# Moving the difference attention's first units into the projection of two layers

**Trace summary.** The page is one execution under the profiler, slowest core; times in us unless marked ns, Lnnn a source line. Parts: engine busy times, 40 slices in busy tenths (PEclk is TensorE's granted clock), DMA queues, the critical chain, the costliest instruction groups (busy, mean ns, idle before and its releaser), DMA issues.

```text
span 2109.1 us, 26253 instructions
## 1 busy us (share of the span) xinstructions
PE 2022.2 (96%) x9511; PEld 1659.9 (79%) x9516; DVE 1642.2 (78%) x2014; ACT 1342.5 (64%) x1862; POOL 66.0 (3%) x103
## 2 busy tenths in 40 slices
PE   8978999997899999999999999999999999999998
PEld 7756788885678888888888888888877887787886
DVE  5777777786769999999999999999986655556554
ACT  4354444445548888888888888888865445655443
POOL 0000000000000000000000000000000000000000
PEclk8988999998999999999999999999999999999999
DMA  9923588681159999999999999999985554424551
GB/s 397 376 80 135 196 313 312 259 305 66 63 213 386 371 384 372 385 372 388 375 377 389 369 386 365 386 372 389 411 331 219 181 194 152 154 78 160 180 193 47
DMA packets 83528, 584.16 MB, mean 277 GB/s; under 512 B 9440, under 2 KB 10080, under 8 KB 15184
## 3 DMA queue, kind: packets, MB, share of 16 engines
q1 hardware_dynamic: 71264, 516.98, 63.5%
q0 software_dynamic: 9696, 59.15, 7.4%
q10 hardware_dynamic: 2448, 6.42, 0.9%
HBM read 576.75 MB, written 5.77 MB: 276 GB/s over the span
## 4 chain that ended last, share of the span: by engine, by line
PE 88%; DVE 7%; DMA 2%; ACT 2%; issue 1%; POOL 0%; ACTq 0%; DVEq 0%
PE ps L677 27%; PE ps L653 17%; PE ps L655 17%; PE ps L654 17%; DMA Z<-in_ada 2%; PE ps L973 1%; PE ps L1167 1%; PE ps L935 1%; PE ps L783 1%; PE ps L598 1%; DVE ps L2319 1%; DVE xt_words L2348 1%; PE ps L709 1%; PE ps L950 1%; DVE weights_low L2087 0%
## 5 line engine op out<-in xcount | busy, mean ns | idle before, releaser
L2652 DVE TENSOR_TENSOR weights_low<-ring,weights_high 128x1024 fp32r<-128x1024 f32 x668 | 794.3, 1223 | 50.6 <-ACT weights_high L1762 41.8
L1762 ACT ACTIVATE weights_high<-ring 128x1024 fp32r<-128x1024 f32 x668 | 705.0, 1060 | 79.1 <-PE ps L655 64.2
L1371 ACT ACTIVATE weights_high<-ring 128x1024 fp32r<-128x1024 f32 x298 | 314.0, 1059 | 295.9 <-PE ps L677 206.4
L2087 DVE TENSOR_TENSOR weights_low<-ring,weights_high 128x1024 fp32r<-128x1024 f32 x298 | 361.8, 1223 | 166.3 <-ACT weights_high L1371 164.3
L653 PE MATMUL ps<-weights_high,xt_high 128*128 128x512 f32 x932 | 374.5, 402 | 2.3 <-DVE xt_low L2669 1.2
L655 PE MATMUL ps<-weights_high,xt_low 128*128 128x512 f32 x932 | 364.5, 391 | 0.0
L654 PE MATMUL ps<-weights_low,xt_high 128*128 128x512 f32 x932 | 363.7, 390 | 0.0
L653 PE MATMUL ps<-weights_high,hT_high 128*128 128x512 f32 x688 | 268.9, 391 | 1.2 <-DVE hT_low L2662 1.2
L655 PE MATMUL ps<-weights_high,hT_low 128*128 128x512 f32 x688 | 267.8, 389 | 0.0
L654 PE MATMUL ps<-weights_low,hT_high 128*128 128x512 f32 x688 | 267.7, 389 | 0.0
L677 PE MATMUL ps<-weights_high,xt_high 128*128 128x512 f32 x900 | 253.2, 404 | 0.9 <-ACT xt_high L1390 0.9
(11 more groups left out here) (300 smaller groups left out, 1585.8 us busy)
## 6 DMA issues: line engine op xcount, KB each, us to landing
ring<-in_stream SPq DMA_DIRECT2D x483, 1024.0 KB, 5.6
Z<-in_ada POOLq DMA_DIRECT2D x40, 1024.0 KB, 6.8
Z<-in_ada SPq DMA_DIRECT2D x4, 1024.0 KB, 11.4
result_store<-arena POOLq DMA_DIRECT2D x7, 512.0 KB, 7.7
ring<-in_ada SPq DMA_DIRECT2D x2, 1024.0 KB, 18.4
arena<-in_ada SPq DMA_DIRECT2D x2, 1024.0 KB, 25.4
Z<-in_dil POOLq DMA_DIRECT2D x1, 2048.0 KB, 9.8
Z<-in_na POOLq DMA_DIRECT2D x1, 2048.0 KB, 11.8
```

The costliest lines, as they stand in the source:

```text
L1371: act.activation(WH[:, p % SPLITS, :], ring[:, chunk % RING, half * PIECE:(half + 1) * PIECE], ACT.Copy).then_inc(hi_ready, 1)
L1762: act.activation(WH[:, slot, :], raw, ACT.Copy).then_inc(m["hi_ready"], 1)
L2087: nc.vector.tensor_tensor(WL[:, p % SPLITS, :], ring[:, chunk % RING, half * PIECE:(half + 1) * PIECE], WH[:, p % SPLITS, :].bitcast(F32), ...
L2652: nc.vector.tensor_tensor(WL[:, slot, :], raw, WH[:, slot, :].bitcast(F32), ALU.subtract).then_inc(m["lo_ready"], 1)
```

**Starting point.**

- median of 3 runs: 2108.95 us (2106.79 to 2110.9)
- profiled execution: 2110.77 us, its span 2109.1 us
- PE busy: 2022.2 us (96%)
- DVE busy: 1642.2 us (78%)
- ACT busy: 1342.5 us (64%)
- mean granted TensorE clock: 0.977
- projection and attention of layer 0: about 48 to 188 us
- projection and attention of layer 1: about 422 to 564 us

**Task.**

```python
hn = adaln(x, mix_norm_g[l], sh_m, sc_m)
(a_q, a_k, a_v, b_qd, b_kvd, b_kr, c_q, c_k, c_v,
 c_qi, c_ki, c_wi, d_q, d_k, d_v) = jnp.split(hn @ w_in[l], IN_SPLITS, axis=-1)
o_a = diff_attention(a_q, a_k, a_v, diff_lambda[l], diff_norm_g[l], l)
o_b = latent_attention(b_qd, b_kvd, b_kr, ...)
o_c = indexed_sparse_attention(c_q, c_k, c_v, c_qi, c_ki, c_wi)
o_d = chunk_band_attention(d_q, d_k, d_v, band_rel_bias[l])
y = jnp.concatenate([o_a, o_b, o_c, o_d], axis=-1) @ w_out[l]
x = x + g_m * y
```

```python
logits = einsum('bqhcd,bshcd->bchqs', qb, k) * scale + bias      # ALiBi, masked by chunks of 64
p = softmax(logits)
p = p[:, 0] - lam * p[:, 1]
o = einsum('bhqs,bshe->bqhe', p, v)                              # then rmsnorm per head
```

**Modification.** The A units' queries and keys are turned, scored, and (for the first block) biased and exponentiated during the projection of both first layers. `QK["A"]` and two sets of probabilities (`first_PR`, used by A00, A01, I00 and I01) move into the accumulators' buffer Z, whose first 2048 words are free then; the first units' sums get `first_den`. The fills A0 and A1 go to banks 0 and 1 instead of 7. PE does the fills behind piece 8 (q 2, pair 0), scores A00 and A01 behind pieces 12 and 13, A10 and A11 behind pieces 21 and 22. ACT copies the fills behind the high half of piece 12, does the probabilities of A00 and A01 behind those of pieces 20 and 21, and the latent squares (and in layer 0 the lambdas' exponential) ahead of the last `copy_out`. DVE does the biases A00 and A01 behind the low halves of pieces 16 and 18, and behind the last piece bias A10, the request of the latent roots, bias A11, the latent norm, the lambdas (layer 0) and combine(0), all ahead of `prepare_index`. The order of units becomes A00 A01 A10 A11 I00 I01 I10 I11 in SCORED and WEIGHED, and the lists of the attention are rearranged up to the fill D0 and the bias of B00; what follows stays.

```diff
@@ -156,9 +156,9 @@
-SCORED = Order("A00 A01 I00 I01 A10 A11 I10 I11 B00 B10 D00 D10 C00 C10", "N00 N10 N01 N11 L00 L10 L01 L11")
+SCORED = Order("A00 A01 A10 A11 I00 I01 I10 I11 B00 B10 D00 D10 C00 C10", "N00 N10 N01 N11 L00 L10 L01 L11")
 BIASED = Order("A00 A01 A10 A11 B00 B10 D00 D10 C00 C10", "N00 N10 N01 N11 L00 L10 L01 L11")
-WEIGHED = Order("A00 A01 I00 I01 A10 A11 I10 I11 B00 B10 D00 D10 C00 C10", "N00 N10 N01 N11 L00 L10 L01 L11")
+WEIGHED = Order("A00 A01 A10 A11 I00 I01 I10 I11 B00 B10 D00 D10 C00 C10", "N00 N10 N01 N11 L00 L10 L01 L11")
 TURNED = Order("A01 A11 B00 B10 D00 D10 C00 C10", "N00 N10 N01 N11 L00 L10 L01 L11")
...
@@ -266,12 +266,14 @@
         flag = sb("flag", [1, 1], I32)
+        first_den = sb("first_den", [P, 2, 4])
         ps = ctx.enter_context(nc.psum_tensor("ps", [P, 8, 512], F32))
-        QK = {"A": arena[:, 0:1024], "B": arena[:, 0:2048], "latent": arena[:, 1024:1792], "C": arena[:, 2048:3584],
+        QK = {"A": Z[:, 0:D], "B": arena[:, 0:2048], "latent": arena[:, 1024:1792], "C": arena[:, 2048:3584],
               "D": xt_words[:, 2304:3328], "N0": Z[:, 8192:8192 + D], "N1": Z[:, 8192 + D:8192 + 2 * D],
...
         PR = arena[:, 4096:6144].rearrange("p (u s k) -> p u s k", u=2, s=4)
+        first_PR = Z[:, D:2 * D].rearrange("p (u s k) -> p u s k", u=2, s=4)
         UQ = arena[:, 6144:6912].rearrange("p (k n) -> p k n", k=2)
...
@@ -286,6 +288,20 @@
         ada_ring = Z[:, 6 * D:Z_WORDS].rearrange("p (s n) -> p s n", s=ADA_RING)
+        def probabilities_at(layer, name):
+            par = place(layer, name) % 2
+            if layer == LAYERS:
+                return wide_PR[:, par]
+            return first_PR[:, par] if name in ("A00", "A01", "I00", "I01") else PR[:, par]
+        def sums_at(layer, name):
+            n = place(layer, name)
+            if layer == LAYERS:
+                return wide_den[:, n, :]
+            return first_den[:, n, :] if n < 2 else den[:, n, :]
...
@@ -745,6 +762,17 @@
                         up_piece(GEMM_CHUNK[g] + 2 * q + pair // 2, pair % 2, banks, pair, t if q == 0 else None)
+                        if (q, pair) == (2, 0):
+                            first_fill("A0")
+                            first_fill("A1")
+                        if (q, pair) == (3, 0):
+                            score(layer, "A00")
+                        if (q, pair) == (3, 1):
+                            score(layer, "A01")
+                        if (q, pair) == (5, 1):
+                            score(layer, "A10")
+                        if (q, pair) == (5, 2):
+                            score(layer, "A11")
...
@@ -854,10 +882,19 @@
-                col = {"A0": A_Q, "A1": A_K, "C0": C_Q, "C1": C_K, "C2": C_QI, "D0": D_Q, "D1": D_K, "B0": B_QD}[name]
+                col = {"C0": C_Q, "C1": C_K, "C2": C_QI, "D0": D_Q, "D1": D_K, "B0": B_QD}[name]
                 if name == "B0":
...
                 turned_tiles(layer, name, [lambda b, c=c: PROJ[:, b, c:c + P] for c in (col, col + P)])
+            def first_fill(name):
+                for i in range(2):
+                    for b in range(NB):
+                        c = {"A0": A_Q, "A1": A_K}[name] + i * P
+                        m = nc.tensor.transpose(ps[:, int(name[1]), i * T + b * P:i * T + (b + 1) * P], PROJ[:, b, c:c + P],
+                                                ident[:, :])
+                m.then_inc(fill_ps, 1)
...
@@ -977,31 +1014,25 @@
                 pe.wait_ge(gemm_out, gemm_outs(2 * layer + 1))
-                fill(layer, "A0")
-                fill(layer, "A1")
-                score(layer, "A00")
                 fill_index_keys(layer)
-                score(layer, "A01")
+                turn(layer, "A01")
                 fill(layer, "C2")
...
                 fill(layer, "B0")
+                values(layer, "A01")
                 score(layer, "I01")
-                turn(layer, "A01")
                 fill_latent_keys(layer)
                 latent_queries(layer, 0)
-                score(layer, "A10")
+                turn(layer, "A11")
                 latent_queries(layer, 1)
-                values(layer, "A01")
+                score(layer, "I10")
                 latent_values(layer, 0)
-                score(layer, "A11")
+                score(layer, "I11")
                 latent_values(layer, 1)
                 fill(layer, "C0")
-                score(layer, "I10")
                 fill_heads(layer, "B6")
                 fill_heads(layer, "B7")
-                score(layer, "I11")
                 fill_heads(layer, "B8")
-                turn(layer, "A11")
                 fill_heads(layer, "B9")
...
@@ -1499,13 +1530,26 @@
                         xt_split_hi(t, j)
+                layer = g // 2
                 for q in range(1, GEMM_GROUPS[g]):
...
                         split_hi(GEMM_CHUNK[g] + 2 * q + i // 2, i % 2)
+                        if (q, i) == (3, 0):
+                            copy_first_fill(layer, "A0")
+                            copy_first_fill(layer, "A1")
+                        if (q, i) == (5, 0):
+                            probabilities(layer, "A00")
+                        if (q, i) == (5, 1):
+                            probabilities(layer, "A01")
                         if i == 3:
...
                         loads(const_pairs, const_in)
+                act.wait_ge(gemm_out, gemm_outs(g) + 6)
+                latent_squares(layer)
+                if g == 0:
+                    act.wait_ge(lam_exp_in, 1)
+                    act.activation(lamc[:, 0:4], lamc[:, 4:8], ACT.Exp).then_inc(lam_exp_out, 1)
                 copy_out(GEMM_GROUPS[g] - 1)
...
@@ -1576,6 +1620,12 @@
+            def copy_first_fill(layer, name):
+                act.wait_ge(fill_ps, FILLED(layer, name))
+                i = int(name[1])
+                act.activation(QK["A"][:, i * 512:(i + 1) * 512], ps[:, i, :], ACT.Copy).then_inc(filled, 1)
             def copy_wide_fill(name):
...
@@ -1632,8 +1682,9 @@
                 par = n % 2
-                if n >= 2:
-                    old = UNIT[SCORED.names(layer)[n - 2]]
+                before = {"I00": "A00", "I01": "A01", "I10": "A10", "I11": "A11"}.get(name, SCORED.names(layer)[n - 2])
+                if n >= 2 and name not in ("A10", "A11"):
+                    old = UNIT[before]
...
@@ -1666,32 +1716,27 @@
-                copy_fill(layer, "A0")
-                copy_fill(layer, "A1")
-                latent_squares(layer)
+                probabilities(layer, "A10")
                 copy_index_keys(layer)
-                probabilities(layer, "A00")
+                copy_pT(layer, "A01")
+                probabilities(layer, "A11")
                 copy_fill(layer, "C2")
-                probabilities(layer, "A01")
+                probabilities(layer, "I00")
                 copy_latent(layer, "B0")
-                probabilities(layer, "I00")
+                probabilities(layer, "I01")
                 copy_latent(layer, "B1")
-                probabilities(layer, "I01")
-                copy_pT(layer, "A01")
                 copy_latent_out(layer, "B2")
+                copy_pT(layer, "A11")
                 copy_latent_out(layer, "B3")
+                probabilities(layer, "I10")
                 copy_latent_out(layer, "B4")
-                probabilities(layer, "A10")
+                probabilities(layer, "I11")
                 copy_latent_out(layer, "B5")
                 copy_fill(layer, "C0")
-                probabilities(layer, "A11")
                 copy_heads(layer, "B6")
                 copy_heads(layer, "B7")
-                probabilities(layer, "I10")
                 copy_heads(layer, "B8")
                 copy_heads(layer, "B9")
-                probabilities(layer, "I11")
-                copy_pT(layer, "A11")
                 copy_fill(layer, "D0")
...
@@ -1865,8 +1910,6 @@
-            act.wait_ge(lam_exp_in, 1)
-            act.activation(lamc[:, 0:4], lamc[:, 4:8], ACT.Exp).then_inc(lam_exp_out, 1)
             loads([(UKV, d["ukv"][0]), (UQ.rearrange("p k n -> p (k n)"), d["uq"][0])], latent_in)
...
@@ -2092,14 +2135,28 @@
             def projection_lo(g):
+                layer = g // 2
                 for p in range(SPLITS, 4 * GEMM_GROUPS[g]):
                     split_lo(GEMM_CHUNK[g] + p // 2, p % 2)
+                    if p == 16:
+                        if g == 0:
+                            dve.wait_ge(const_in, 16 * N_CONST)
+                        bias(layer, "A00")
+                    if p == 18:
+                        bias(layer, "A01")
                     if g == 0 and p % 2 == 1:
...
                     lambda_sums()
+                bias(layer, "A10")
+                asked = ask_latent(layer)
+                bias(layer, "A11")
+                norm_latent(layer, asked)
+                if layer == 0:
+                    lambdas()
+                combine(layer, 0)
...
@@ -2421,10 +2477,14 @@
```

(21 more changed lines are left out.)

27 lines of the change are left out of this document (13 added, 14 removed).

**Estimate beforehand.** TensorE's matmuls bound most of the span (78% of the chain); only the attentions of layers 0 and 1 could move. Layer 1 +2.1 and layer 0 +5.6 sum to +7.7 on 2108.95: 2116.6 us, range 2107 to 2121.

**Outcome.** Run time stayed within half a per cent, up by 0.23%.

The changed kernel takes 2115.14 us (median of 20 runs, 2112.03 to 2119.89), the kernel before, run beside it, 2111.03 (20 runs). The ratio is 1.0023, 95% interval 1.0014 to 1.0031: slower by 0.23%, 4.9 us (3.0 to 6.5). The prediction was 2116.6, +7.7; its direction and its case hold, its size is above the interval. The profiled execution took 2117.07 with a span of 2115.4, 6.3 over the profiled execution of before (2109.1). The granted clock over the whole is 0.973 (before 0.977).

The account below looks back on a forecast made before the run.

Parts of the forecast that it names:

- The chain from the index keys to B5: Both attentions: this chain replaces the old wait, leaving DVE some 8 us idle before rope_latent.
- the rival that only DVE's list counts: Both attentions: B5 comes before DVE finishes I01, the 8 us wait is gone, together -8.3 us; chance 0.14.
- the insertion in layer 1: Layer 1's projection: transposes and scores put between pieces lengthen the stage by their full 4.7 us.
- The wait behind it: Layer 1, after the projection: PE waits about 2.4 us until the index keys can be turned.
- the ada transfer: Layer 0's last accumulation step: its transfer, issued up to 2.4 us later, moves the end to 110.8, keys to 121.2.
- the lower bound: Layer 0's last accumulation step: ends at 109.4 if its transfer lands as before; the other bound was 112.0.
- third rival: Both attentions: full clock and a punctual transfer in layer 0 give +0.3 us, no measurable change; chance 0.22.
- the chain's length: Index keys' turn to copy B5: 22.5 us against 19.8 before; full clock would make it 3.0 us shorter per layer.
- From rope to B00: Both attentions, rope_latent to B00's bias: 13.6 us, against 15.6 before, since combine(1) no longer stands there.
- a shift there is a shift at the end: From DVE's bias of B00 on, all three engines' lists are unchanged, so its shift passes whole to the end.
- main case: Both attentions: the chain to B5 takes the old wait's place, +7.7 us, own range +4.5 to +10.5; chance 0.47.
- the projection's end in layer 0: Layer 0: 2.3 us of insertion hidden in waits, 2.3 added, 1.4 of new waiting; PE ends near 113.3.

Follow-up runs that it names:

- select_before_rope: Changed kernel with DVE's select_keys(0) put ahead of rope_latent in both layers: 2115.18 us, 1.0020 against the kernel before.
- busy_start: Changed kernel plus matmuls on constant data filling TensorE's gaps between the projection's end and B00's scores, both layers: 2112.2 us, 1.0006 against the kernel before.
- doubled insertion: Changed kernel with 22 idle matmuls more in each of the first two projections: 2120.29 us, 1.0057 against the kernel before.
- early keys: Changed kernel with prepare_index right behind A11's bias and C2's fill and copy ahead of A01's turn and A11's exponentials: 2105.08 us, 0.9968 against the kernel before.
- best kernel: Changed kernel with index keys prepared early, scores I10 and I11 later, idle matmuls ahead of the keys and between head fills: 2102.36 us, 0.9947 against the kernel before.
- two short reorderings: Changed kernel with index keys prepared and filled early and scores I10 and I11 behind C0 and B7, no idle matmuls: 2103.69 us, 0.9963 against the kernel before.
- index_scores_late: Changed kernel with scores I10 and I11 and their ReLUs put back behind fills C0 and B7: 2112.63 us, 1.0011 against the kernel before.

**Why the prediction was right, and where not.**

**Right: the case.** The chain from the index keys to B5 took the place of the old wait. DVE waits 7.05 us for B5 in both layers (about 8 forecast), and a shorter chain gave time back: clearly with the keys earlier, about half the loss with the scores out of it, while the rival that only DVE's list counts fell with `select_before_rope`.

**Right: the insertion in layer 1.** 4.7 us forecast, 5.26 measured, and 4.84 for as much again when doubled: it is paid in full where PE is the bound. The wait behind it, 2.4 us before the keys' turn, was 2.54.

**Off, the ada transfer (the step that turns the index keys of layer 0 at 121.2).** The transfer was not late. The last accumulation step ran from 106.55 to 109.15 without a wait, where the lower bound had its end (109.4, I took 110.8), and the keys were turned at 119.37. 1.8 us too much, nearly all of it this term; PE waited 5.2 us for the keys and not 8. So one half of the third rival, the punctual transfer, came true; the other, a full clock, did not (0.78).

**Off, the chain's length.** 22.5 us forecast, 21.55 and 21.25 measured. Of it the half clock is 2.3 and 1.9 us, not 3.0, as `busy_start` shows. From rope to B00 13.6 was exact. In layer 1 B00 comes 1.6 us later relative to the projection's start (+2.1 forecast), in layer 0 2.5 later relative to 56 us (+5.6 forecast).

**Wrong: "a shift there is a shift at the end".** I took the part behind B00 as a fixed length because its lists are the same. It took 39.9 us after and 36.3 before in layer 0, with the same work on DVE, at another clock. This +3.65 in layer 0 and +0.88 in layer 1, nowhere in the sum, made good in the profiled execution what the transfer and the chain had too much. So the sum of 7.7 lies near the 9.0 that the two layers show there by two errors that cancel; over many runs the loss is 4.9, and the profiled executions of both kernels are one draw each. The step behind it is the choice of DVE's bias of B00 as the one event that stands for all engines: PE's lists are the same from there too, but PE reached them 3.8 us later relative to that event, and then met the half clock at another place.

**Luck in the number.** The time of 2116.6 lies 1.5 us from the measured 2115.14 because the three runs of before that it stands on had a median 2.1 us under that of the twenty beside the result. The shift is the fair measure: 7.7 forecast, 4.9 measured, near the lower end of the main case's own range (4.5).

**Of no weight: the projection's end in layer 0.** PE's +4.2 there (3.6 forecast) does not reach the keys, as the forecast's own chain, which ran over DVE, had it. The doubled insertion shows how near it was: there, with the score A11 1.4 us later and DVE's list 1.1 us earlier, the score set them. The forecast's +3.6 also had other parts (2.3 hidden, 1.4 of new waiting); measured, PE's waits for low halves fell from 3.5 to 2.4 us, so all of the insertion but 1.1 was added.

**Open.** The split of the loss between the layers, how much of it lies behind B00 in a usual execution, which of the two moves of the early keys gave their gain and how much of it is usual, and why the idle matmuls behind B00 hurt the best kernel.

**What to carry to other kernels.**

Work moved out of a stage pays only as far as the next serial chain lets it: here DVE got over 14 us of idle time in each layer and no earlier end, until the first event of that chain was moved too; with two short reorderings the same change went from 0.23% slower to 0.37% faster. Before booking a move, find what the freed engine will wait for, and start that chain as early as its data allow, ahead of work that has slack. What is put between the pieces of a stage bound by TensorE is paid there in full, and must win more than that behind it.

**What the runs showed of the hardware.**

The stage behind B00, whose lists only the nine idle matmuls ever changed, took between 33.9 and 40.8 us, and mostly longer where the granted clock was lower. It is no rule without exceptions: layer 1 of `index_scores_late` took 34.8 us at a clock of 0.85, layer 0 of the kernel before 36.3 at 0.86. The early-keys kernel shows a short and a long stage in one execution, layers 0 and 1:

```profile
149.80:184.80 35.00, 29.91 (x202) 23.93 (x201) 28.66 (x61) 19.69 (x63) 1.01 (x1) 0.89 0.00 1
524.40:564.40 40.00, 35.20 (x204) 28.03 (x202) 28.29 (x61) 19.97 (x63) 1.01 (x1) 0.76 0.00 1
```

The instructions are the same but for layer constants, and 5 us lie between 0.89 and 0.76. What shifts this stage by a few microseconds can therefore win or lose as much as the change itself. The scatter between executions of one kernel goes with the clock too: over the 102 runs of the kernel before beside the experiments the spans lie between 2098.7 and 2116.3 us and the mean clocks between 0.981 and 0.972, with a correlation of -0.85 and 1.6 us for each 0.001. The changed kernel's twenty runs have a mean of 0.9736, those 102 one of 0.9765; by that slope, as an estimate, 4 to 5 us and so most of the loss go with the lower clock. It does not say what lowers it, and a clock held up by idle matmuls is not worth as much: `busy_start` has 0.9798 and still took 2112.2 us. Idle matmuls did not master it: at the same two places they went with 4.7 us less in one kernel's layer 0 and 3.1 more in another's layer 1.
